# Early pieces in arrays of their own, first numbers from the corner, split last units, routes between dots: one change to an eight-core block kernel

## The chip, the cores and the metric

The kernel runs on the 8 cores of one Trainium2 chip. Each core computes 64 of the 512 tokens and nothing is exchanged. The metric is the device time of the slowest core, in microseconds (us); lower is better. Cores 0 to 3 are one die, cores 4 to 7 the other.

## The reference, cut to what matters

One block: differential attention and latent (MLA) attention, gated and merged, then a sparse feed-forward part called PEER. Its routing and its experts are what the end of the kernel works on:

```
q = einsum('bsd,dp->bsp', h, w_query).reshape(b, s, 8 heads, 2, 128)
scores = einsum('bshcp,hcnp->bshcn', q, sub_keys)
s1, i1 = top_k(scores[..., 0, :], 16);  s2, i2 = top_k(scores[..., 1, :], 16)
cand = s1[:, None] + s2[None, :]                # 16 x 16 sums per token and head
cidx = i1 * 128 + i2
top, pos = top_k(cand, 16);  eidx = cidx at pos;  gate = softmax(top)
a = gelu(h . u_table[eidx]);  out = sum over heads and 16 of gate * a * v_table[eidx]
```

So each token reads 8 heads x 16 experts, a row of u and a row of v each, 1024 float32 numbers a row.

## The kernel before

**Layout of the work.** Every core computes the keys of all 512 tokens and the queries of its own 64. The 128 partitions hold, in the PEER part, two halves of the heads for 64 tokens, so one gather of 128 rows serves one (head pair, rank) and is called a unit: 4 rounds x 16 ranks = 64 units. The table `experts` holds u and v side by side, 8 KB a row; a unit is 128 x 8 KB = 1.049 MB.

**The start.** SyncE (SP) issues loads in a fixed order: the first half tile of key weights, x piece 0, the second half tile, x piece 1, key tile 1, x pieces 2 to 4 (`load_x`, `load_keys`). The x pieces are column ranges of one array with rows of 16 KB, and the key tiles column ranges of an array with rows of 16 KB. ScalarE makes a rounded part of each chunk (`x_hi`, `w_hi`), VectorE the rest (`x_lo`, `w_lo`), and TensorE multiplies the parts chunk by chunk in `first_key_products`: tile 0 as its chunks come, tile 1 three steps behind it. Later key tiles, the own queries and the attention follow on TensorE in one written order. GpSimd (POOL) sums the squares of x meanwhile, and TensorE adds them over the partitions after key tile 3 (`sum_mm`).

**The middle.** `turn_probs` turns the probabilities of a tile: for the four differential tiles by a product with `diag`, a 128 x 128 matrix whose right half repeats the left; only the left 64 columns are read later.

**Routing.** `route(k)` runs on VectorE: `top16` of two score rows (maximum of 8, index, replace, maximum of 8, index), the 256 sums `cand`, `top16` of those, then `numbers_of`, which turns positions into expert numbers `chosen`. In round 0 number 0 is written right after the first indices (`best_numbered`), numbers 1 to 7 after the first 8 of `cand` (`numbered` 1) and numbers 8 to 15 at the end.

**Experts.** POOL issues unit i as an indirect DMA into one of `DEEP` = 8 ring slots, once its numbers stand and, from unit 8 on, once unit i - 8 has been summed. For each unit VectorE makes the dot of u with h2 (`dotted`), ScalarE the gelu and a scaled diagonal (`weighed`), TensorE two products of 512 columns into bank 7 (`summed`). `gates_of(k)` on VectorE makes the 16 gated diagonals of a round; it waits for `pick_exps(k)` on ScalarE. All queues run in the order written: VectorE does route(0), route(1), dot 0, gates_of(0), dots 1 and on, with `ROUTED_AT` = {8: 2, 22: 3} naming the dot ahead of which a route stands and `GATED_AT` the dot behind which gates_of stands. At the end VectorE adds bank 7 to x2 and SP stores the result.

## Time and profile before

| what | value |
|---|---|
| median of 3 runs | 435.15 us (434.63 to 435.64) |
| the profiled execution's own time | 436.27 us |
| span of the profile, slowest core (core 7) | 434.2 us |
| spans of the 8 cores | 428.0 to 434.2 us |
| TensorE matmul busy, of the span | 332.1 us, 76% |
| VectorE, ScalarE, POOL busy | 208.8, 145.6, 81.8 us |
| DMA moved | 125.06 MB |

The profile's times count from the first instruction of a core. A timeline row reads: start, duration, engine, line, operation, output <- input, shape, count, and in square brackets the idle time of the engine before it with what ended it. A row of a table of windows gives a stretch and in it the busy time (and number of records) of each engine, the granted TensorE clock as a share, the mean busy share of the 16 DMA engines and the GB/s they moved.

### The profile page before, as it was taken

The numbers are of one execution on the slowest core, as the hardware profiler recorded it, in microseconds if no ns is written. First come the engines' busy times: TensorE is split into PE (matmuls) and PEld (weight loads), VectorE is DVE, ScalarE is ACT, GpSimd is POOL, SyncE is SP. The second block draws the span as 40 slices with busy tenths as digits, with TensorE's granted clock in tenths as the row PEclk, the third lists the DMA queues.
The fourth block names the chain that finished last, engine by engine and source line by source line (L and its number), as shares of the span: only waits on it lengthen the run. The fifth ranks groups of instructions, "written<-read, shape, count | busy, mean of one in ns | idle before, by whom it ended". The sixth has DMA issues, their size and how long they took to land.

```text
span 434.2 us, 4377 instructions; the slowest of 8 cores (428.0 to 434.2 us)
## 1 busy us (share of the span) xinstructions
PE 332.1 (76%) x1550; PEld 162.4 (37%) x1550; DVE 208.8 (48%) x449; ACT 145.6 (34%) x331; POOL 81.8 (19%) x89
## 2 busy tenths in 40 slices
PE   1599999999999999999976652855266666666665
PEld 0477676777555477666643210200010101010100
DVE  2518433231687760012278699546953443434343
ACT  3533543443559652150211424311421212121211
POOL 0099000000000000000015060523052323232200
PEclk9999999999999999989997896755585555555556
DMA  7993899947392796999928999999999999999993
GB/s 164 275 345 136 276 286 279 386 160 285 117 338 127 254 328 242 341 337 297 326 106 254 309 337 344 345 341 341 346 338 309 343 343 348 341 346 340 335 330 126
DMA packets 15960, 125.06 MB, mean 288 GB/s; under 512 B 1823, under 2 KB 1951, under 8 KB 4292
## 3 DMA queue, kind: packets, MB, share of 16 engines
q0 software_dynamic: 9504, 68.16, 46.7%
q1 hardware_dynamic: 5996, 55.39, 37.7%
q10 hardware_dynamic: 440, 1.24, 1.0%
q8 instruction: 12, 0.20, 0.2%
q14 instruction: 8, 0.07, 0.1%
HBM read 124.52 MB, written 0.27 MB: 287 GB/s over the span
## 4 chain that ended last, share of the span: by engine, by line
PE 52%; DMA 29%; DVE 11%; issue 3%; ACT 3%; SPq 1%; POOL 0%; POOLq 0%; DVEq 0%; ACTq 0%
DMA ring<-in_experts,chosen 26%; PE wide_bank L443 15%; PE wide_bank L463 12%; PE wide_bank L839 4%; DVE region_c L1436 4%; PE wide_bank L688 3%; PE wide_bank L470 3%; PE wide_bank L478 3%; DMA ring<-in_xT 3%; PE wide_bank L514 2%; PE wide_bank L696 2%; PE wide_bank L536 1%; PE wide_bank L550 1%; PE wide_bank L534 1%; PE wide_bank L529 1%
## 5 line engine op out<-in xcount | busy, mean ns | idle before, releaser
L839 PE MATMUL wide_bank<-ring,region_c 128*64 128x512 f32 x256 | 111.3, 983 | 76.4 <-ACT region_c L849 75.8
L1436 DVE CUSTOM_DVE_ANT_0 region_c<-ring,wide_bank 128x1024 f32<-128x1024 f32 x64 | 78.1, 1221 | 82.5 <-DMA ring<-in_experts,chosen 80.8
L429 POOL DMA_INDIRECT ring<-in_experts,chosen x64 | 60.2, 940 | 304.6 <-DVE chosen L1397 177.6
L839 PEld LDWEIGHTS wide_bank<-ring,region_c 128*64 128x64 f32 x256 | 19.3, 194 | 167.2 <-ACT region_c L849 157.1
L1088 ACT ACTIVATE region_b<-region_b,small 128x1 f32<-128x1 f32 x64 | 18.8, 293 | 135.3 <-DVE region_b L1436 134.6
L463 PE MATMUL wide_bank<-x_part,w_part 128*128 128x512 f32 x216 | 51.9, 396 | 0.0
L463 PEld LDWEIGHTS wide_bank<-x_part,w_part 128*128 128x128 f32 x216 | 39.9, 188 | 10.8 <-issue 2.8
L1104 DVE TENSOR_TENSOR w_part<-ring,w_part 128x1024 fp32r<-128x1024 f32 x10 | 12.7, 1266 | 44.8 <-ACT w_part L849 44.8
L478 PE MATMUL wide_bank<-x_part,w_part 128*128 128x512 f32 x48 | 14.6, 465 | 14.4 <-ACT x_part L849 14.4
L443 PE MATMUL wide_bank<-ring,hoT 128*64 128x256 f32 x192 | 21.9, 381 | 0.0
L877 ACT ACTIVATE room_a<-wide_bank 128x512 f32<-128x512 f32 x18 | 10.7, 594 | 28.2 <-PE wide_bank L463 16.8
L478 PEld LDWEIGHTS wide_bank<-x_part,w_part 128*128 128x128 f32 x48 | 10.6, 229 | 17.9 <-issue 15.7
L849 ACT ACTIVATE w_part<-ring 128x1024 fp32r<-128x1024 f32 (+1 forms) x12 | 11.8, 987 | 15.2 <-DMA ring<-in_w 15.2
L443 PEld LDWEIGHTS wide_bank<-ring,hoT 128*64 128x64 f32 x192 | 13.5, 137 | 8.7 <-issue 2.3
L443 PE MATMUL wide_bank<-ring,region_b 128*64 128x256 f32 x128 | 15.6, 388 | 0.7 <-ACT region_b L849 0.6
L688 PE MATMUL wide_bank<-room_e,ring 128*128 128x256 f32 x64 | 14.5, 379 | 0.0
L470 PE MATMUL wide_bank<-ckv_part,uk_part 128*128 128x512 f32 x48 | 12.7, 407 | 0.0
L688 PEld LDWEIGHTS wide_bank<-room_e,ring 128*128 128x128 f32 x64 | 11.8, 190 | 1.4
L443 PE MATMUL wide_bank<-ring,logits 128*64 128x256 f32 x96 | 12.3, 419 | 0.0
L849 ACT ACTIVATE region_c<-room_a,region_b 128x64 f32<-128x64 f32 x32 | 11.1, 348 | 1.3 <-DVE room_a L1423 0.3
L849 ACT ACTIVATE region_c<-room_e,region_b 128x64 f32<-128x64 f32 x32 | 11.1, 348 | 1.0
L1317 DVE TENSOR_TENSOR logits<-wide_bank,rtotal 128x512 f32<-128x512 f32 x1 | 0.7, 692 | 22.1 <-PE wide_bank L713 22.1
(249 smaller groups left out, 400.8 us busy)
## 6 DMA issues: line engine op xcount, KB each, us to landing
ring<-in_w SPq DMA_DIRECT2D x14, 2048.0 KB, 13.7
ring<-in_w SPq DMA_DIRECT2D x2, 1536.0 KB, 11.9
ring<-in_w SPq DMA_DIRECT2D x2, 1152.0 KB, 9.7
ring<-in_xtok SPq DMA_DIRECT2D x1, 2048.0 KB, 10.1
region_a<-in_w SPq DMA_DIRECT2D x1, 2048.0 KB, 10.3
room_e<-in_w SPq DMA_DIRECT2D x1, 2048.0 KB, 15.8
room_b<-in_w SPq DMA_DIRECT2D x1, 2048.0 KB, 21.7
ring<-in_w SPq DMA_DIRECT2D x3, 512.0 KB, 11.1
```

The source lines that it names most:

```text
L429: nc.gpsimd.indirect_dma_start(pair_rows(i % DEEP), None, dram["experts"][:, :], bass.IndirectOffsetOnAxis(ap=chosen[:, i:i + 1], axis=0)) ...
L443: ins = mm(dest[g * OWN:(g + 1) * OWN, col:col + width], left(c, g), right[c][:, g * width:(g + 1) * width], start=(first and c == order[0 ...
L463: last = mm(dest, w_part[k % 2][a][:, c * P:(c + 1) * P], x_part[b][:, c, :], start=(c == 0 and n == 0), stop=(c == DC - 1 and n == 2))
L470: last = mm(dest, uk_part[a][:, c, col:col + P], ckv_part[b][c], start=(c == 0 and n == 0), stop=(c == RC - 1 and n == 2))
L478: return mm(bank[2 + k], w_part[k][a][:, c * P:(c + 1) * P], x_part[b][:, c, :], start=start, stop=stop)
L688: last = mm(dest[:, k * 256:(k + 1) * 256], x_tok[b][:, c * P:(c + 1) * P], weightT[:, b, :], start=(b == 0), stop=(b == TB - 1))
L839: last = mm(bank[7][g * OWN:(g + 1) * OWN, :], weighted_eye[:, i % DIAGS, :], expert_rows(1, i % DEEP)[:, g * HALF:(g + 1) * HALF], start= ...
L849: return nc.scalar.activation(dest, source, ACT.Copy, scale=scale)
L877: nc.scalar.activation(squares[:, n % 4, :], source, ACT.Square).then_inc(k_sq, 1)
L1088: nc.scalar.activation(gelu[:, i:i + 1], dots[:, i:i + 1], ACT.Gelu, scale=small[:, 6:7]).then_inc(gelued, 1)
L1104: v.tensor_tensor(w_part[k % 2][1][:], key_weights(k), w_part[k % 2][0][:].bitcast(F32), ALU.subtract).then_inc(w_lo, 1)
L1436: v.tensor_tensor_reduce(product, expert_rows(0, i % DEEP), h2_rows, 1.0, 0.0, ALU.mult, ALU.add, dots[:, i:i + 1]).then_inc(dotted, 1)
```

## The change

Nine edits:

1. Each x piece (`x0` to `x4`) and each of the first key tiles (`keys0`, `keys512`, `keys1024`, ...) is an array of its own in DRAM, with no gaps between its rows. The bytes are the same.
2. SP issues x pieces 2 and 3 ahead of key tile 1.
3. `LAG` = 6: key tile 1 follows tile 0 by six steps rather than three, and its parts are made after chunk 5 rather than after chunk 1.
4. `sum_mm` stands behind the first product of own queries.
5. `diag` and its product have 64 columns rather than 128.
6. In round 0 the 8 best sums come from the 8 x 8 corner of the sums (the best 8 of 256 sums of sorted values always lie there), before the second 8 of each score row are looked for. Numbers 1 to 7 follow from it, and `cand` starts `top16` at its third step.
7. Route 1 stands ahead of dot 4, route 2 of dot 12, route 3 of dot 24; `pick_exps(0)` stands behind the scores of round 2 on ScalarE, the others between the units.
8. Units 62 and 63 are two indirect DMAs each, first the u rows, then the v rows, with numbers of their own (`last_rows`).
9. A unit is summed by four products of 256 columns into two banks; the last add and the store are done by halves.

```diff
-ROUTED_AT = {8: 2, 22: 3}
-GATED_AT = {0: 0, 3: 1, 11: 2, 25: 3}
+ROUTED_AT = {4: 1, 12: 2, 24: 3}
+GATED_AT = {0: 0, 7: 1, 15: 2, 27: 3}
...
+LAG = 6
...
-                sp.dma_start(ring[0][:, cols], dram["xT"][:, cols]).then_inc(x_in[n], 16)
+                sp.dma_start(ring[0][:, cols], dram[f"x{n}"][:, :]).then_inc(x_in[n], 16)
...
-                sp.dma_start(ring[1][:, a:b], dram["w"][1][:, a:b]).then_inc(signal, 16)
+                sp.dma_start(ring[1][:, a:b], dram[f"keys{a}"][:, :]).then_inc(signal, 16)
...
+                if i < UNITS - LAST:
+                    nc.gpsimd.indirect_dma_start(
+                        pair_rows(i % DEEP), None, dram["experts"][:, :],
...
+                    pool.wait_ge(last_numbered, 2)
+                    for table, landed_rows in enumerate((rows_in[i % DEEP], last_v_in[n])):
+                        nc.gpsimd.indirect_dma_start(
+                            expert_rows(table, i % DEEP), None, dram["experts"].rearrange("n (t d) -> (n t) d", t=2),
...
-                    c = step - 3
+                    c = step - LAG
...
-                    last = (mm(dest, part, diag[:, a % 2, :], start=True, stop=True) if a < DA_TILES
+                    last = (mm(dest[:, 0:OWN], part, diag[:, a % 2, :], start=True, stop=True) if a < DA_TILES
...
-            pe.wait_ge(x_summed, 1)
-            mm(bank[0], ones[:], x_sum[:], start=True, stop=True).then_inc(sum_mm, 1)
             pe.wait_ge(own_normed, DC)
             pe.wait_ge(rowed, 2)
             pe.wait_ge(*landed("qa0"))
             halves(bank[6], own_half, slot("qa0", DC), every).then_inc(qa_mm, 1)
 
+            pe.wait_ge(x_summed, 1)
+            mm(bank[0], ones[:], x_sum[:], start=True, stop=True).then_inc(sum_mm, 1)
...
+                if i >= UNITS - LAST:
+                    pe.wait_ge(last_v_in[i - (UNITS - LAST)], 16)
+                for half in range(2):
+                    for g in range(2):
+                        at = g * HALF + half * 256
+                        last = mm(bank[SUM_BANKS[half]][g * OWN:(g + 1) * OWN, 0:256], weighted_eye[:, i % DIAGS, :],
+                                  expert_rows(1, i % DEEP)[:, at:at + 256], start=(i == 0), stop=(i == UNITS - 1))
+                    if half == 0 and i == UNITS - 1:
+                        last.then_inc(half_summed, 1)
...
-            pick_exps(0)
-            pick_exps(1)
+                if k == 2:
+                    pick_exps(0)
...
+                    chain(v.max(best[:, 0, 0:EARLY], cand_corner))
+                    chain(v.max_index(pos[:, 0, 0:EARLY], best[:, 0, 0:EARLY], cand_corner))
+                    numbers_of(0, 0, EARLY, 3, EARLY)
                     top16(*found, range(2, 5))
...
             route(0)
-            route(1)
             dve.wait_ge(h2_spread, 1)
```

On SP, at the very start, these loads stood in a row before (in_w is key weights, in_xT is x):

```order
L346 DMA ring<-in_w 128x512
L343 DMA ring<-in_xT 128x512
L346 DMA ring<-in_w 128x512
L343 DMA ring<-in_xT 128x512
L346 DMA ring<-in_w 128x1024
L343 DMA ring<-in_xT 128x1024 x3
```

And now:

```order
L353 DMA ring<-in_keys 128x512
L350 DMA ring<-in_x 128x512
L353 DMA ring<-in_keys 128x512
L350 DMA ring<-in_x 128x512
L350 DMA ring<-in_x 128x1024 x2
L353 DMA ring<-in_keys 128x1024
L350 DMA ring<-in_x 128x1024
```

Key tile 1 has moved behind x pieces 2 and 3.

On VectorE, inside route(0), the numbers 1 to 7 (the last row) stood behind the second indices of the score rows and behind work on all 256 sums before:

```order
L1361 MAX_INDEX top_i<-top,region_a 128x8 x2
L1400 CAST top_f<-top_i 128x32
L1401 TENSOR_TENSOR region_a<-top 128x256
L1353 MAX best<-region_a 128x8
L1355 MAX_INDEX pos<-best,region_a 128x8
L1369 TENSOR_SCALAR half_i<-pos 128x8
L1370 TENSOR_SCALAR half_i<-pos 128x8
L1371 CAST half_f<-half_i 128x2x8
L1372 TENSOR_TENSOR region_c<-half_f,consts 128x2x128
L1374 TENSOR_TENSOR region_c<-region_c,top_f 128x2x128
L1376 TENSOR_REDUCE region_b<-region_c 128x2x8
L1379 SCALAR_TENSOR_TENSOR chosen<-region_b 128x7
```

Now they stand ten instructions behind number 0 (the second row):

```order
L1422 CAST top_f<-top_i 128x2x8
L1423 SCALAR_TENSOR_TENSOR chosen<-top_f 128x1
L1428 TENSOR_TENSOR region_a<-top 128x64
L1431 MAX best<-region_a 128x8
L1432 MAX_INDEX pos<-best,region_a 128x8
L1394 TENSOR_SCALAR half_i<-pos 128x8
L1395 TENSOR_SCALAR half_i<-pos 128x8
L1396 CAST half_f<-half_i 128x2x8
L1398 TENSOR_TENSOR region_c<-half_f,consts 128x2x8x8
L1400 TENSOR_TENSOR region_c<-region_c,top_f 128x2x8x8
L1402 TENSOR_REDUCE region_b<-region_c 128x2x8
L1405 SCALAR_TENSOR_TENSOR chosen<-region_b 128x7
```

The replace, the second maxima and the second indices of the score rows have moved behind the last of these rows.

On VectorE, at the end of route(0) (first row: numbers 8 to 15), route(1) followed at once before:

```order
L1379 SCALAR_TENSOR_TENSOR chosen<-region_b 128x8
L1353 MAX top<-region_a 128x8 x2
L1355 MAX_INDEX top_i<-top,region_a 128x8 x2
L1357 MATCH_REPLACE region_a<-top,region_a 128x128 x2
L1359 MAX top<-region_a 128x8 x2
```

Now dot 0 (the two ISA rows) and gates_of(0) follow:

```order
L1405 SCALAR_TENSOR_TENSOR chosen<-region_b 128x8
L1471 ISA region_c,region_b<-ring,wide_bank 128x1024
L1471 ISA region_b 128x1
L1455 TENSOR_REDUCE gate_sum<-region_b 128x1
L1456 RECIPROCAL gate_sum<-gate_sum 128x1
L1457 TENSOR_SCALAR region_b<-region_b,gate_sum 128x16
L1459 TENSOR_TENSOR room_a<-consts,region_b 128x1024
```

Route(1) has moved behind dot 3.

## Rows read from the trace of the kernel before

**Rows 1.** The page: its first line.
```profile
span 434.2 us, 4377 instructions; the slowest of 8 cores (428.0 to 434.2 us)
```

**Rows 2.** Windows of core 7 in the expert stage.
```profile
226.00:230.00 4.00, 3.93 (x40) 2.46 (x38) 3.70 (x14) 0.38 (x1) 2.59 (x3) 1.00 0.18 47
230.00:234.00 4.00, 0.69 (x2) 0.29 (x2) 3.78 (x20) 0.47 (x1) 3.15 (x4) 0.83 0.93 326
234.00:246.00 12.00, 7.54 (x50) 4.51 (x50) 8.00 (x23) 3.98 (x10) 0.94 (x1) 0.77 0.98 289
246.00:254.00 8.00, 6.03 (x20) 1.53 (x20) 7.40 (x14) 2.76 (x10) 3.75 (x4) 0.79 0.99 340
300.00:400.00 100.00, 59.48 (x130) 9.97 (x132) 48.80 (x99) 23.29 (x68) 30.56 (x33) 0.53 0.99 339
```

**Rows 3.** Timeline of core 7: the last unit, the last add and the store.
```profile
427.26 1.22 DVE L1436 CUSTOM_DVE_ANT_0 region_c<-ring,wide_bank 128x1024 f32<-128x1024 f32 x1 [1.23 <-DMA ring<-in_experts,chosen]
...
429.25 1.72 PE L839 MATMUL wide_bank<-ring,region_c 128*64 128x512 f32 x4 [0.49 <-ACT region_c L849]
431.02 0.69 DVE L1441 TENSOR_TENSOR region_b<-region_b,wide_bank 128x512 f32<-128x512 f32 x1 [2.53 <-PE wide_bank L839]
431.74 0.35 SPq L394 DMA_DIRECT2D out<-region_b  x1
```

**Rows 4.** Timeline of core 7: POOL issues units 0 and 1.
```profile
221.56 1.03 POOL L429 DMA_INDIRECT ring<-in_experts,chosen  x1 [177.60 <-DVE chosen L1397]
...
226.87 0.98 POOL L429 DMA_INDIRECT ring<-in_experts,chosen  x1 [4.28 <-DVE chosen L1379]
```

**Rows 5.** Timeline of core 7 at the start: x chunks, first key products, what follows them.
```profile
17.20 11.79 PE L478 MATMUL wide_bank<-x_part,w_part 128*128 128x512 f32 x43 [4.64 <-ACT x_part L849]
19.71 0.72 ACT L849 ACTIVATE x_part<-ring,consts 128x512 fp32r<-128x512 f32 x1 [0.70 <-DMA ring<-in_xT]
...
28.92 1.02 PE L559 MATMUL wide_bank<-onehot,relb 33*4 33x512 f32 x2
```

**Rows 6.** Windows 2 to 14 us: core 7, then core 6.
```profile
2.00:14.00 12.00, 2.81 (x5) 1.34 (x5) 3.64 (x10) 3.49 (x6) 0.00 (x0) 1.00 0.93 195
2.00:14.00 12.00, 3.94 (x8) 2.37 (x9) 5.67 (x13) 5.57 (x8) 0.00 (x0) 1.00 0.99 299
```

**Rows 7.** Windows of core 7, TensorE alone, in the first key products.
```profile
17.00:21.00 4.00, 3.80 (x9) 1.00 1.09 324
21.00:25.00 4.00, 4.00 (x19) 1.00 1.02 327
```

**Rows 8.** Timeline of core 6: end of the first products, unit 0.
```profile
24.32 1.02 PE L559 MATMUL wide_bank<-onehot,relb 33*4 33x512 f32 x2
...
217.77 1.03 POOL L429 DMA_INDIRECT ring<-in_experts,chosen  x1 [178.14 <-DVE chosen L1397]
```

**Rows 9.** Timeline of core 7: products with diag, weight loads of one-column products.
```profile
139.07 1.16 PE L550 MATMUL wide_bank<-diag,logits 128*128 128x128 f32 x8
...
214.71 0.53 PEld L821 LDWEIGHTS wide_bank<-small,consts 128*128 128x128 f32 x4
```

**Rows 10.** Timeline of core 7: end of route(0), scores, first dot, first sum, unit 8.
```profile
230.01 0.17 DVE L1379 SCALAR_TENSOR_TENSOR chosen<-region_b 128x8 uint32<-128x8 f32 x1
...
237.27 0.38 ACT L849 ACTIVATE region_a<-wide_bank 128x256 f32<-128x256 f32 x1 [2.66 <-PE wide_bank L802]
...
239.70 1.22 DVE L1436 CUSTOM_DVE_ANT_0 region_c<-ring,wide_bank 128x1024 f32<-128x1024 f32 x1
...
243.30 0.38 ACT L849 ACTIVATE region_a<-wide_bank 128x256 f32<-128x256 f32 x1 [0.76 <-PE wide_bank L802]
...
246.21 5.35 PE L839 MATMUL wide_bank<-ring,region_c 128*64 128x512 f32 x16 [2.96 <-ACT region_c L849]
...
248.96 0.94 POOL L429 DMA_INDIRECT ring<-in_experts,chosen  x1 [13.79 <-PE wide_bank L839]
```

**Rows 11.** Timeline of core 7: an instruction of numbers_of on 256 elements.
```profile
225.06 0.43 DVE L1372 TENSOR_TENSOR region_c<-half_f,consts 128x256 f32<-128x256 f32 x1
```

More of the change, by code:

```diff
@@ L189, in program @@
     q = room_d[:, 2 * T:].rearrange("p (j n) -> p j n", n=MLA_QK)
-    qnT, diag = sb("qnT", [P, PAIRS, P]), sb("diag", [P, 2, P])
+    qnT, diag = sb("qnT", [P, PAIRS, P]), sb("diag", [P, 2, OWN])
     with ExitStack() as alias:
@@ L351, in _ @@
             load_x(1)
+            load_x(2)
+            load_x(3)
             load_keys(D, 2 * D, ka_in[0])
-            for n in range(2, len(X_PIECES)):
-                load_x(n)
+            load_x(4)
             sp.dma_start(hoT[:], dram["x_ownT"][:, :, :]).then_inc(own_in, 16)
@@ L391, in _ @@
             sp.dma_start(room_b[:], dram["w"][len(STREAM) + 5][:, :]).then_inc(query_in[2], 16)
-            sp.wait_ge(finished, 1)
-            sp.dma_start(out[:, :], merged).then_inc(stored, 16)
-            sp.wait_ge(stored, 16)
+            for half in range(2):
+                cols = slice(half * 256, (half + 1) * 256)
+                sp.wait_ge(finished, half + 1)
+                sp.dma_start(out[:, cols], merged[:, cols]).then_inc(stored, 16)
+            sp.wait_ge(stored, 32)
         @block.gpsimd
@@ L478, in product @@
                     return mm(bank[2 + k], w_part[k][a][:, c * P:(c + 1) * P], x_part[b][:, c, :], start=start, stop=stop)
-                for step in range(DC + 3):
+                for step in range(DC + LAG):
                     if step < DC:
@@ L837, in _ @@
                 pe.wait_ge(rows_in[i % DEEP], 16 * (i // DEEP + 1))
-                for g in range(2):
-                    last = mm(bank[7][g * OWN:(g + 1) * OWN, :], weighted_eye[:, i % DIAGS, :],
-                              expert_rows(1, i % DEEP)[:, g * HALF:(g + 1) * HALF], start=(i == 0),
-                              stop=(i == UNITS - 1))
+                if i >= UNITS - LAST:
+                    pe.wait_ge(last_v_in[i - (UNITS - LAST)], 16)
+                for half in range(2):
+                    for g in range(2):
[4 more added lines that the diff above has]
+                        last.then_inc(half_summed, 1)
                 last.then_inc(summed, 1)
@@ L910, in _ @@
                     half_of_first(1, w_hi)
-                if c == 1:
+                if c == LAG - 1:
                     weights_hi(1)
@@ L1187, in _ @@
                     half_of_first(1, w_hi, w_lo)
-                if c == 1:
+                if c == LAG - 1:
                     weights_lo(1)
@@ L1439, in _ @@
                     gates_of(GATED_AT[i])
-            dve.wait_ge(summed, UNITS)
-            v.tensor_tensor(merged, x2, bank[7], ALU.add).then_inc(finished, 1)
+            for half, (signal, count) in enumerate(((half_summed, 1), (summed, UNITS))):
+                cols = slice(half * 256, (half + 1) * 256)
+                dve.wait_ge(signal, count)
+                v.tensor_tensor(merged[:, cols], x2[:, cols], bank[SUM_BANKS[half]][:, 0:256], ALU.add).then_inc(finished, 1)
 def shape_constants(core):
@@ L1537 @@
               "rel_bias": a["rel_bias"], "experts": np.concatenate([a["peer_u"][0], a["peer_v"][0]], axis=1)}
+    shared.update({f"x{n}": np.ascontiguousarray(xT[:, start:end].reshape(P, -1)) for n, (start, end) in enumerate(X_PIECES)})
+    for start, end in ((0, HALF), (HALF, D), (D, 2 * D), (2 * D, 3 * D), (3 * D, 4 * D)):
+        shared[f"keys{start}"] = np.ascontiguousarray(w[1][:, start:end])
     ffn = by_half(np.repeat(a["ffn_norm"][0][None], OWN, axis=0))
```

68 lines of the change are left out of this document (41 added, 27 removed).

## The prediction, made before the changed kernel had run

> **What bounds the kernel now.** I read the page's first line, then windows by stage. The slowest core's span is 434.2 us [rows 1]; the profiled execution took 436.27 us, 2.07 more, and lies 1.12 above the median of 435.15. The sum is made against 436.27 and carried over to the median.
>
> The windows of the expert stage show its bound: from 300 to 400 us the DMA engines are 0.99 busy at 339 GB/s while TensorE works 59.48 of 100 us [rows 2]. A unit of 1.049 MB takes 1.049/339 = 3.09 us; the four products of the last unit take 1.72 us [rows 3]. So from unit 0 on the experts' bytes set the pace, and an edit pays there only if it starts them earlier, closes a gap in them, or shortens what follows the last byte. In the windows of 226 to 230 us they move at 47 GB/s [rows 2]: unit 0 is issued at 221.56, unit 1 only at 226.87 [rows 4]. The last dot starts at 427.26, the store is issued at 431.74 [rows 3], and the span ends at 434.2: 6.9 us after the last landing.
>
> Ahead of unit 0 TensorE sets the time. It waits 4.64 us for ScalarE's `x_part`, which waited for x, and runs 43 products from 17.20 to 28.92 us [rows 5].
>
> **The change part by part.**
>
> *Start: order and `LAG` (edits 2, 3).* Key tile 1 is 128x1024 float32, 0.52 MB; at core 7's 195 GB/s [rows 6] it holds up x pieces 2 and 3 by 2.7 us. The last x piece still comes behind the same bytes: its first chunk is taken up by ScalarE at 19.71 [rows 5], ready at 20.4. What TensorE must do after that is 3 products each of chunks 6 and 7, one late one and tile 1's 24: 31. In the windows TensorE ran 9 records in its first 4 us and 19 in the next 4 [rows 7], so 0.21 us each once warm: 31 x 0.21 = 6.5, at 0.24 with some waits 7.4, ending at 27 to 27.9 instead of 28.92. If it comes out of an idle stretch again, 9 of the 31 take 4 us and 22 take 4.6: end at 29.1, a loss of 0.2. I take 1.0, bounds -0.5 and 1.9.
>
> *Start: arrays of their own (edit 1).* From 2 to 14 us core 7 gets 195 GB/s and core 6 299 [rows 6], with the DMA engines 0.93 and 0.99 busy at both rates: so what they read or write holds them up, not a lack of loads. Whether the 16 KB rows have part in it no row shows. Below: 0. Above: core 7 draws level with core 6, whose first products end at 24.32 [rows 8] against 28.92: 4.60. The rows speak nearer to 0, since core 6 reads the same layout at 299; I take 1.0 for the slow core of a pair, 0.3 for the other. The Trainium skill ("DMA: Bandwidth & Descriptors", section "Latency and other measured facts") says that tiles read with power-of-two row pitches from 512 KiB up lose bandwidth and that they should lie contiguously; our pitch is far smaller. By its rule applied here anyway core 7 would gain most of the 4.60, which is rival 1 below.
>
> *Carrying it to the end.* Core 7 is 4.60 late at L559 and 3.79 at unit 0 (221.56 against 217.77) [rows 4, 8]: 82% gets through. At the end the pair shares memory: a unit takes 3.09 us with both running, and the last landings, core 7 alone, are 1.22 + 1.23 = 2.46 apart [rows 3]. If the pair starts L apart, its slow core ends 64 x 3.09 + L x (2 - 3.09/2.46) behind the start of the fast one; each us of less lag is worth 0.74. Fast core 1.0 + 0.3 = 1.3 earlier, lag 0.7 less: 0.82 x (1.3 + 0.52) = **1.5**.
>
> *`sum_mm` (edit 4).* 0: one product moved behind others on TensorE, whose result is needed later; if TensorE came early it would wait on POOL's `x_sum`. Should it wait, the own queries are already done.
>
> *`diag` (edit 5).* Eight products with `diag` take 1.16 us, 0.145 each [rows 9]; four tiles hold 32, 4.6 us, so halving would give at most 2.3. But each loads 128 columns of weights (the probabilities), which the edit leaves. Four products of one column at 214.71 have weight loads of 0.53 us, 0.13 each [rows 9], so with next to nothing behind them they still come 0.13 apart. I take 32 x half of 0.015 = **0.2**, bounds 0 and 0.5 (the 0.015 per product). The Trainium skill ("TensorE: Matmul & The Clock Gate", section "LDWEIGHTS (loading the stationary operand)") gives a load's time as columns/1.2 ns, 107 ns for 128 columns whatever is multiplied; by it, too, this edit gains next to nothing.
>
> *Corner (edit 6).* Unit 1 now waits for ten small operations behind number 0, each between 0.17 [rows 10] and the 0.43 us of a 256-element one [rows 11]; at a mean of 0.24, 2.4 us instead of 5.31. It is issued 2.9 us earlier and the gap at 226 to 230 closes. But the ring takes 8 units. Before, units 1 to 7 are 7.34 MB: 1.30 by 234, 3.47 more by 246, and the remaining 2.57 at 340 GB/s last until 253.5 [rows 2]. Unit 8 is issued at 248.96, behind the first sum [rows 10], and brings bytes 3.1 later (unit 1: 226.87 to 230), at 252.1: 1.4 to spare. After, the 7.34 MB end at 250.6, while the first sum hardly moves: it waits for gates_of(0), so for `pick_exps(0)`, so for the score copies of round 2 on ScalarE (237.27 and, for the next round, 243.30 [rows 10]), which do not move. I give it 0.5, since `pick_exps(1)` is gone from before it. Unit 8 then brings bytes at 251.6: DMA is dry for 1.0, and core 7 gains 1.9. A core without that late score copy gains up to 2.9. I take **2.2**; bounds 0 (the dry stretch grows to 2.9) and 2.9.
>
> *Routes between dots (edit 7).* 0, hidden by the eight units in flight. Check: copy of round 2 ends 237.65, exp of the same shape 0.38, gates_of(0) one operation like a dot (1.22) and four of 0.17: 239.9. Dots 1 to 3 end at 243.6, route 1 takes as long as before (230.01 to 239.70 [rows 10]), 9.7, and dot 4 ends at 254.5. From the end of a dot to the end of its sum are 431 - 428.5 = 2.5 us [rows 3], so unit 12 is issued at 257.1 and brings bytes at 260.2 to 260.5. Units 8 to 11 last from 251.6 to 264.0. 3.5 us to spare. Queued behind route 1 on VectorE are dots 4 to 11, and POOL's units 12 on wait for their sums; this is where a late score copy would hurt (rival 4).
>
> *Last units and halves (edits 8, 9).* The u rows of unit 63 are half its bytes, so the last dot can start 1.23 us before the last byte. Before, 1.99 us pass from landing to the products (427.26 to 429.25 [rows 3]); now 0.76, saving 1.2. Four products of 256 columns for two of 512 cost the same columns; the half add and half store overlap the other half: 0.69/2 for the add and about 0.2 for a smaller last transfer. **1.7**, bounds 1.2 and 2.0. Two more issues on POOL (about 1 us each, like those of [rows 4]) stand in its waiting time.
>
> *Sum.* 1.5 + 0.2 + 2.2 + 1.7 = 5.6: 436.27 becomes 430.7, the median 435.15 becomes **429.5**.
>
> **Rivals.** (1) *The rows' layout was what held the slow cores back.* Then the slow core gains 4.60 by edit 1 more than its partner: 0.82 x (1.3 + 0.74 x 4.6) = 3.9 at the start, 8.0 in all, 427.1. For it: four of eight cores are slow in one and the same layout; against: the other four are not. 0.2. (2) *The ring gives the corner back.* The first sum comes as late as before or later, unit 8 with it, and the bytes stop instead at 250: 5.6 - 2.2 = 3.4, 431.7. For it: the score copy sits ahead of it, 2.66 idle [rows 10]. 0.15. (3) *The start gives nothing*, because TensorE starts cold after its gap or waits for `x_part` as before: 4.1, 431.0. 0.12. (4) *Slower: route 1 in the way of dot 4.* If the scores of round 2 come so late that route 1 starts later than its 3.5 us to spare plus the 5.6 gained, 9.1 us late, the kernel loses; at 12 us late 435.15 - 5.6 + 8.5 = 438.1. The copy was 2.66 us late in this trace [rows 10], so 9.1 is far off. 0.05. (5) *Nothing gained*: 0.03. The forecast keeps 0.45; its own range is 428 to 431.
>
> **Range and chances.** What a measurement of this kernel can tell from no change is 0.2%, 0.9 us, so 434.3 to 436.0. From 426.0 (rival 1 with the upper bounds of the tail) to 432.5 (rival 2 with half the start missing) holds the forecast and most of rivals 1 to 3. Faster 0.92, same 0.03, slower 0.05.
>
> **What would show it.** L559 on core 7 at 27 to 28 us and 2 to 14 us at little over 195 GB/s; at 24 to 25 us and near 299, rival 1; at 28.9, rival 3. Unit 1 issued about 2.4 us behind unit 0 with no slack window between them. Unit 8's issue less than 1 us earlier against unit 0 than before, and 1 us without DMA ahead of its bytes; if 2.9 long, rival 2. Dot 4 behind route 1 with the DMA engines at 0.98 and more throughout. `diag` products still 0.12 or more apart. From the last landing of v rows to the span's end 5.2 us instead of 6.9. The prediction is wrong if the experts' rate itself changes, since 1% of 64 x 3.09 is 2 us and no term holds it.

## The result

| kernel | median us | lowest to highest |
|---|---|---|
| before | 434.89 | 433.94 to 435.64 (4 runs) |
| changed | 430.41 | 430.04 to 430.96 (4 runs) |

Ratio 0.9897, 95% interval 0.9880 to 0.9914: faster by 4.48 us, where 5.6 had been forecast (429.5, range 426.0 to 432.5). The profiled execution of the changed kernel took 430.96 us; that of the kernel before, 436.27, was its slowest on record. Core 7 is the last in both profiles. In most executions of the second group of experiments below, two or more cores took some 24 us longer than the others, and its times and ratios use only executions in which none did (undisturbed ones below).

The page's first line of the changed kernel:

```profile
span 429.2 us, 4902 instructions; the slowest of 8 cores (421.5 to 429.2 us)
```

**The start.** Timeline of TensorE on core 7, changed kernel (columns as in [rows 5]); L579 and L549 are what L559 and L529 were, L490 is L470:

```profile
24.01 1.02 PE L579 MATMUL wide_bank<-onehot,relb 33*4 33x512 f32 x2
...
118.09 2.68 PE L490 MATMUL wide_bank<-ckv_part,uk_part 128*128 128x512 f32 x6 [2.57 <-issue]
120.70 1.64 PE L657 MATMUL wide_bank<-room_d,ones 64*128 64x512 f32 x2
122.27 1.08 PE L549 MATMUL wide_bank<-region_b,room_c 128*64 128x512 f32 x4
```

The same stretch in the kernel before:

```profile
119.68 1.64 PE L470 MATMUL wide_bank<-ckv_part,uk_part 128*128 128x512 f32 x6
121.24 1.12 PE L637 MATMUL wide_bank<-room_d,ones 64*128 64x512 f32 x2
122.29 1.08 PE L529 MATMUL wide_bank<-region_b,room_c 128*64 128x512 f32 x4
```

The first products of core 7 end 4.91 us earlier (24.01 against 28.92, [rows 5]); rival 1 had said 4.60. At 122.3 us nothing of it is left. TensorE comes to L490 early, idles 2.57 us, and then takes 2.68 us for what took 1.64. Two rows of ScalarE's timeline show why, first the changed kernel's, then that of before; they copy the weights `uk`:

```profile
107.67 2.00 ACT L874 ACTIVATE uk_part<-ring 128x1024 fp32r<-128x1024 f32 x2 [9.97 <-DMA ring<-in_w]
```

```profile
109.25 1.06 ACT L849 ACTIVATE uk_part<-ring 128x1024 fp32r<-128x1024 f32 x1 [7.37 <-DMA ring<-in_w]
```

Those weights come only 1.58 us earlier, and on them hangs the chain on VectorE and ScalarE for which L490 waits: on every core whose TensorE waits there, in all the traces, L490 starts 10.4 us behind the first copy of `uk`. What follows the idle stretch runs at a granted clock of 0.57 (the window of 118 to 122 us below), so mostly at 1.2 GHz instead of 2.4.

Core 7 is not the only one. In six other traces of the changed kernel and its variants eight cores show the same: TensorE waits 1.8 to 2.3 us at L490, runs at half clock behind it, and needs 3.1 us more from there to unit 0 than the other cores. In six of these seven traces the slowest core of the chip is one of them. Waits of 1.9 to 2.6 us on six more cores were followed by no such fall, and no row says what decides. The kernel with edits 1 to 3 alone, whose longest wait there is 1.47 us, shows no fall in its trace.

**Windows of core 7**, changed kernel, to be held against [rows 2, 6]:

```profile
2.00:14.00 12.00, 4.92 (x10) 3.15 (x11) 5.90 (x14) 5.86 (x9) 0.00 (x0) 1.00 0.95 270
118.00:122.00 4.00, 3.91 (x8) 2.12 (x8) 3.47 (x9) 2.72 (x6) 0.00 (x0) 0.57 0.96 315
226.00:230.00 4.00, 1.13 (x12) 0.46 (x8) 2.02 (x5) 0.00 (x0) 2.81 (x3) 1.00 1.04 301
234.00:237.00 3.00, 3.00 (x20) 1.86 (x18) 1.87 (x5) 0.49 (x2) 0.00 (x0) 0.50 0.95 289
246.00:248.00 2.00, 2.00 (x12) 1.18 (x10) 1.86 (x8) 0.00 (x0) 1.07 (x2) 0.50 0.54 225
248.00:250.00 2.00, 1.61 (x16) 0.76 (x12) 1.90 (x5) 0.00 (x0) 1.73 (x2) 0.98 0.49 90
300.00:400.00 100.00, 58.38 (x258) 24.29 (x260) 49.79 (x106) 23.47 (x68) 30.05 (x33) 0.55 0.99 337
```

From 2 to 14 us core 7 gets 270 GB/s instead of 195. The gap at 226 to 230 is closed (301 instead of 47 GB/s), and another has opened: from 246 to 250 the DMA engines are half idle. From 300 to 400 us the rate is 337 instead of 339 GB/s, 0.6% lower.

**The corner.** POOL on core 7, units 0, 1 and 8:

```profile
218.76 1.03 POOL L440 DMA_INDIRECT ring<-in_experts,chosen  x1 [178.73 <-DVE chosen L1423]
221.24 0.98 POOL L440 DMA_INDIRECT ring<-in_experts,chosen  x1 [1.45 <-DVE chosen L1405]
...
246.66 0.94 POOL L440 DMA_INDIRECT ring<-in_experts,chosen  x1 [17.18 <-PE wide_bank L863]
```

Unit 1 follows unit 0 by 2.48 us instead of 5.31 [rows 4], but unit 8 by 27.90 instead of 27.40 [rows 10]. What it waits for, in the timeline of the other engines of core 7:

```profile
231.65 0.47 ACT L874 ACTIVATE region_a<-wide_bank,small 128x256 f32<-128x256 f32 x1 [7.54 <-remote]
234.24 5.39 PE L463 MATMUL wide_bank<-room_b,region_b 128*64 128x256 f32 x32
234.50 0.38 ACT L874 ACTIVATE region_a<-wide_bank 128x256 f32<-128x256 f32 x1 [1.22 <-PE wide_bank L822]
...
239.69 0.47 ACT L874 ACTIVATE region_a<-wide_bank,small 128x256 f32<-128x256 f32 x1 [4.69 <-PE wide_bank L463]
...
244.25 5.36 PE L863 MATMUL wide_bank<-ring,region_c 128*64 128x256 f32 x32 [2.47 <-ACT region_c L874]
```

ScalarE takes up round 2's query only after 7.54 us without work (the profile writes "remote" and names no instruction), the scores are copied at 234.50, the gates stand at 236.9. Yet the first sum starts at 244.25: on ScalarE the three copies of round 3 (from 239.69) stand ahead of the first `weighed`, and they wait for round 3's query products. Those are the 32 that start at 234.24; they take 5.39 us at a granted clock of 0.50 up to 237 us, behind TensorE's idle stretch, where they take 3.62 us at 1.00 on core 1, whose scores are not late.

Measured from unit 0, the scores of round 2 are copied on core 7 at 15.7 us in both kernels (core 1 in both: 10.6). What has moved is round 3: its last copy stands at 23.1 us instead of 21.7. In the changed kernel TensorE's products for round 2's scores also wait for a later point of route(0) than before (`shifted` rather than `numbered`). That holds nothing up: VectorE has passed it at 224.95, and the scores come late in the kernel before too.

**`diag` and the tail**, timeline of core 7:

```profile
139.04 1.11 PE L570 MATMUL wide_bank<-diag,logits 128*128 128x64 f32 x8
...
423.28 1.22 DVE L1471 CUSTOM_DVE_ANT_0 region_c<-ring,wide_bank 128x1024 f32<-128x1024 f32 x1 [1.22 <-DMA ring<-in_experts,last_rows]
426.09 0.85 DVE L1478 TENSOR_TENSOR region_b<-region_b,wide_bank 128x256 f32<-128x256 f32 x2 [1.58 <-PE wide_bank L863]
```

Eight `diag` products take 1.11 us instead of 1.16 [rows 9]. From the last dot to the end of the span are 5.92 us instead of 6.94 [rows 3], and that dot now starts on the u rows. Windows of core 7 around the last bytes, first of the kernel before, then of the changed one:

```profile
426.00:427.00 1.00, 0.52 (x4) 0.21 (x4) 0.03 (x2) 0.64 (x2) 0.00 (x0) 0.50 0.16 66
```

```profile
423.00:424.00 1.00, 1.00 (x6) 0.50 (x6) 0.72 (x1) 0.00 (x0) 0.00 (x0) 0.50 0.24 94
```

In quarters of a us the rate falls away at 426.25 before and at 423.25 now. So the last dot started 1.0 us after the bytes had stopped, and now starts as they stop; from there to the end of the span pass 5.9 us instead of 8.0.

What follows the last dot depends on the granted clock of the last products as well. In the two traces of the kernel before it is 7.1 to 7.2 us on cores at 0.50 and 6.3 at 1.00; in the three of the changed kernel 6.6 to 6.9 at 0.50 and 5.7 to 5.8 at 1.00. That is some 0.5 us less at either clock. The mean over all cores is 0.9 us less, since more cores of the changed kernel are above 0.50 there (17 of 24, against 6 of 16).

Core 7's 5.0 us of span, in one sum: unit 0 comes 2.80 earlier (218.76 against 221.56), unit 8 behind it 0.50 later, from unit 8 to the last dot 1.68 shorter (176.62 against 178.30, of which some 1.2, the half unit, are the split), from there to the end 1.02. The 2.80 are not the change's, as the second trace of the kernel before shows below.

### The profile page after: what moved, and what is told of

It is laid out like the page before. It is cut to its first block, busy times and chain, and to the rows that moved or that the text cites. A ratio compares the mean times of both kernels' runs of the same rounds, so it can differ in the third digit from the quotient of the medians.

```text
span 429.2 us, 4902 instructions; the slowest of 8 cores (421.5 to 429.2 us)
## 1 busy us (share of the span) xinstructions
PE 327.6 (76%) x1806; PEld 189.5 (44%) x1806; DVE 210.1 (49%) x455; ACT 147.9 (34%) x333; POOL 83.4 (19%) x91
## 4 chain that ended last, share of the span: by engine, by line
PE 52%; DMA 27%; DVE 9%; ACT 5%; issue 4%; another core or an unknown queue 2%; POOL 2%; SPq 0%; ACTq 0%; POOLq 0%
DMA ring<-in_experts,chosen 21%; PE wide_bank L463 15%; PE wide_bank L483 9%; PE wide_bank L863 5%; DMA ring<-in_experts,last_rows 4%; PE wide_bank L708 3%; PE wide_bank L498 3%; PE wide_bank L490 3%; DVE region_c L1471 2%; DMA ring<-in_x 2%; PE wide_bank L534 2%; PE wide_bank L716 2%; DVE hoT L1223 1%; POOL ring L440 1%
## 5 line engine op out<-in xcount | busy, mean ns | idle before, releaser
L863 PE MATMUL wide_bank<-ring,region_c 128*64 128x256 f32 x512 | 107.6, 577 | 77.1 <-ACT region_c L874 73.0
L440 POOL DMA_INDIRECT ring<-in_experts,chosen x62 | 58.2, 939 | 300.7 <-DVE chosen L1423 178.7
L863 PEld LDWEIGHTS wide_bank<-ring,region_c 128*64 128x64 f32 x512 | 46.8, 199 | 137.7 <-ACT region_c L874 108.2
L902 ACT ACTIVATE room_a<-wide_bank 128x512 f32<-128x512 f32 x18 | 10.7, 594 | 23.9 <-PE wide_bank L483 14.1
L874 ACT ACTIVATE w_part<-ring 128x1024 fp32r<-128x1024 f32 (+1 forms) x12 | 11.8, 987 | 15.3 <-DMA ring<-in_w 10.0
L490 PE MATMUL wide_bank<-ckv_part,uk_part 128*128 128x512 f32 x48 | 13.8, 433 | 2.6 <-issue 2.6
L490 PEld LDWEIGHTS wide_bank<-ckv_part,uk_part 128*128 128x128 f32 x48 | 9.1, 200 | 7.7 <-issue 5.0
L463 PEld LDWEIGHTS wide_bank<-ring,region_b 128*64 128x64 f32 x128 | 9.0, 137 | 5.6 <-issue 1.7
## 6 DMA issues: line engine op xcount, KB each, us to landing
ring<-in_w SPq DMA_DIRECT2D x2, 1152.0 KB, 10.6
```

What stands on the lines that cost most here:

```text
L440: nc.gpsimd.indirect_dma_start(pair_rows(i % DEEP), None, dram["experts"][:, :], bass.IndirectOffsetOnAxis(ap=chosen[:, i:i + 1], axis=0)) ...
L463: ins = mm(dest[g * OWN:(g + 1) * OWN, col:col + width], left(c, g), right[c][:, g * width:(g + 1) * width], start=(first and c == order[0 ...
L490: last = mm(dest, uk_part[a][:, c, col:col + P], ckv_part[b][c], start=(c == 0 and n == 0), stop=(c == RC - 1 and n == 2))
L863: last = mm(bank[SUM_BANKS[half]][g * OWN:(g + 1) * OWN, 0:256], weighted_eye[:, i % DIAGS, :], expert_rows(1, i % DEEP)[:, at:at + 256], ...
L874: return nc.scalar.activation(dest, source, ACT.Copy, scale=scale)
L902: nc.scalar.activation(squares[:, n % 4, :], source, ACT.Square).then_inc(k_sq, 1)
```

## The experiments

Kernels of one group ran on one chip beside the kernel before, which took 434.6, 438.2 and 434.5 us in groups 1, 2 and 3. Ratios to it:

| group | kernel | median us | ratio, 95% interval |
|---|---|---|---|
| 1 | changed, again | 431.10 | 0.9907 (0.9887 to 0.9927) |
| 1 | edit 1 undone | 432.26 | 0.9941 (0.9928 to 0.9955) |
| 1 | edits 2, 3 undone | 431.97 | 0.9930 (0.9913 to 0.9947) |
| 1 | edit 6 undone | 431.38 | 0.9922 (0.9896 to 0.9948) |
| 2 | units 0, 1 summed early | 430.78 (2 of 8 runs) | 0.9829 (0.9810 to 0.9848) |
| 2 | two gathers in flight | 434.71 (2 of 7 runs) | 0.9919 (0.9879 to 0.9959) |
| 2 | edits 8, 9 undone | 434.69 (1 of 6 runs) | 0.992, no interval |
| 2 | edit 7 undone | none (0 of 8 runs) | none |
| 3 | changed, again | 430.00 | 0.9895 (0.9874 to 0.9915) |
| 3 | units 0, 1 summed early | 429.10 | 0.9871 (0.9850 to 0.9892) |
| 3 | before with edits 1 to 3 | 433.04 | 0.9968 (0.9948 to 0.9987) |
| 3 | before, again | 433.60 (1 run) | none |

Since which core of a pair (0 and 1, 2 and 3, ...) is late differs from execution to execution, I also read from each trace the length of the expert stage per pair: from the issue of unit 0 to the last dot, the mean of the pair's two cores. Each such length is of one trace; among the changed kernel's own three traces the pairs of one kind differ by 1.6 to 2.1 us.

**The changed kernel twice more**

> The changed kernel once more, as the measure for the runs beside it. Both theories: 1.0% below the kernel before (0.988 to 0.992). Open, and to be read from its trace: whether the granted clock between 184 and 204 us is 1.00 again on all cores (then it belongs to the change) or falls to 0.81 on some as in the trace before (then it is a matter of the execution); and whether cores 4 to 7 again wait 4 to 5 us for round 2's scores, cores 0 to 3 not.

> The changed kernel again, measure for the runs beside it: 0.989 to 0.992 of the kernel before. Granted clock 1.00 from 184 to 204 us on all cores if that belongs to the change; the dry stretch of the DMA engines near 248 us on the four cores of one die.

Measured 0.9907 and 0.9895. The granted clock was 1.00 from 184 to 204 us on all cores. The late scores of round 2 are there each time on all four cores of one die and on none of the other: dies 1, 0 and 1 in the three traces of the changed kernel. Where they are late, they are copied 15.3 to 15.8 us behind unit 0, dot 1 comes at 17.6 to 18.2 us and unit 8 at 26.8 to 28.0; on the other die these are 10.6, 12.9 and 20.5 to 21.4. In the kernel before it is four cores of one die too, with the scores at 13.8 to 15.8 us in both traces. The length of the expert stage is 203.3 to 204.9 us on the pairs of the late die (mean 204.2) and 201.0 to 203.1 on the others (202.4).

**Edit 1 undone**

```diff
-                sp.dma_start(ring[0][:, cols], dram[f"x{n}"][:, :]).then_inc(x_in[n], 16)
+                sp.dma_start(ring[0][:, cols], dram["xT"][:, cols]).then_inc(x_in[n], 16)
...
-                sp.dma_start(ring[1][:, a:b], dram[f"keys{a}"][:, :]).then_inc(signal, 16)
+                sp.dma_start(ring[1][:, a:b], dram["w"][1][:, a:b]).then_inc(signal, 16)
```

> Edit 1 undone: x and the key tiles are column ranges of the arrays with 16 KB rows again, all else as changed. Theory A (the layout sets the slow cores' early rate): 2 to 14 us on the slow core of each pair falls back from near 300 to about 200 GB/s and its first products end 3 to 4 us later, at 27 to 28 us instead of 24.0; since 4.2 of the 4.9 us are lost again at 115 to 122 us, unit 0 is issued only 0 to 2 us later and the kernel is 0 to 2 us slower. Theory B (the order of the loads and LAG did it): the first products end within 1 us of 24.0 and the time stays.

Windows of its cores 0 and 1:

```profile
2.00:14.00 12.00, 5.12 (x11) 3.24 (x12) 5.77 (x14) 5.86 (x9) 0.00 (x0) 1.00 0.92 242
2.00:14.00 12.00, 3.68 (x8) 2.57 (x9) 5.29 (x13) 5.57 (x9) 0.00 (x0) 1.00 0.94 232
```

Six of eight cores get 228 to 242 GB/s, the two others 297 and 299. The later cores of the four pairs end their first products at 28.7 us in the mean (27.8 to 29.5); in the changed kernel, in the same group, at 24.0, all eight cores with 265 to 282 GB/s. Theory A holds in this trace: the layout sets the rate. The time goes up by 0.34%, 1.5 us: a third of the 4.7.

**Edits 2 and 3 undone**

```diff
-LAG = 6
+LAG = 3
...
-            load_x(2)
-            load_x(3)
             load_keys(D, 2 * D, ka_in[0])
-            load_x(4)
+            for n in range(2, len(X_PIECES)):
+                load_x(n)
...
-                if c == LAG - 1:
+                if c == 1:
```

> Edits 2 and 3 undone: key tile 1 ahead of x pieces 2 and 3, tile 1's products three steps behind; the arrays of their own stay. Theory A (layout): rate stays near 300 GB/s on both cores of a pair and the first products end at 24 to 25 us; time within 0.5 us of the changed kernel. Theory B (order and LAG): they end at 27 us or later on the slow cores. The prediction's term for these edits was 1.0 us at the first products.

The rates stay (270 to 280 GB/s); the later cores' first products end at 25.3 us in the mean instead of 24.0. The order and `LAG` are worth that 1.2 there, near the forecast's 1.0, and 0.23%, 1.0 us, in the time; the interval overlaps that of the changed kernel, so the 1.0 is likely, not shown.

**Edits 1 to 3 alone**

> The kernel before with edits 1 to 3 alone. The first products end at 23 to 25.5 us on all cores (before: 24.2 to 28.9). The prediction's term is 1.5 us (0.9966 of the kernel before); the reading of the undone arrays is 0 to 2 us, since the slower core of a pair loses up to 4 us again at 115 to 122 us. If the fall of the granted clock to 0.81 at 184 to 204 us shows here, a later edit removed it; if not, it is these edits or the execution.

0.9968, 1.4 us of 434.5 (0.6 to 2.3); the forecast's term was 1.5. The later cores' first products end at 23.9 us in the mean, 5.1 earlier than in the second trace of the kernel before (29.0); at the row that stood at 122.3 us on core 7 they are 2.9 earlier (119.8 against 122.7), at unit 0 2.9 (216.4 against 219.3). So a good half of the lead passes there, not 82%. The earlier cores of the pairs end their first products 0.15 us earlier and issue unit 0 1.1 us earlier. By the prediction's rule for the shared memory that would make 2.4 us at the end (1.1 + 0.74 x 1.8, the lag being 2.4 instead of 4.2), and 1.4 were measured. Nor do the parts add up: undone one at a time in the changed kernel, edit 1 is worth 1.5 and edits 2 and 3 are worth 1.0, together 2.5.

**The kernel before, a second trace**

> The kernel before once more, for a second trace. If the granted clock falls below 0.9 between 184 and 204 us again on some cores, the fall belongs to the kernel before; if it stays 1.00, to the execution. One core of each pair at 195 to 230 GB/s from 2 to 14 us if the slow start belongs to the kernel; late scores of round 2 on the cores of one die, perhaps the other one.

Windows of its core 7, then from its timeline the row that stood at 122.3 us and unit 0:

```profile
2.00:14.00 12.00, 2.81 (x5) 1.34 (x5) 3.46 (x10) 4.00 (x6) 0.00 (x0) 1.00 0.92 207
188.00:192.00 4.00, 4.00 (x38) 2.58 (x34) 1.19 (x4) 3.44 (x10) 0.00 (x0) 1.00 1.01 319
...
123.91 1.08 PE L529 MATMUL wide_bank<-region_b,room_c 128*64 128x512 f32 x4
...
220.51 1.03 POOL L429 DMA_INDIRECT ring<-in_experts,chosen  x1 [177.12 <-DVE chosen L1397]
```

And windows of core 7 in the first trace of the kernel before:

```profile
184.00:188.00 4.00, 4.00 (x32) 2.60 (x32) 0.86 (x2) 0.84 (x4) 0.00 (x0) 0.85 1.01 311
188.00:192.00 4.00, 4.00 (x30) 2.34 (x28) 1.01 (x3) 3.85 (x7) 0.00 (x0) 0.81 0.96 303
```

The two windows behind these, up to 200 us, read 0.81 as well. From 188 to 192 us 30 products run at a clock of 0.81, 38 at 1.00. The fall was that execution's: the second trace of the same kernel has none, nor has any undisturbed core of the kernels below. From the row at 122 to 124 us to unit 0 core 7 takes 99.3 us in the first trace, 96.6 in the second and 96.5 in the changed kernel, so the fall cost it 2.7 us (estimated from the clock: 16 us x 0.18 = 2.9). So the 2.80 us by which unit 0 of core 7 came earlier, all gained behind 122.3 us, are this and not the change. The slow start, one core of each pair at 196 to 224 GB/s and the other at 271 to 318, is the kernel's.

**Edit 6 undone**

```diff
-                    pe.wait_ge(shifted, 1)
+                    pe.wait_ge(numbered, 1)
...
-                    chain(v.max(best[:, 0, 0:EARLY], cand_corner))
-                    chain(v.max_index(pos[:, 0, 0:EARLY], best[:, 0, 0:EARLY], cand_corner))
-                    numbers_of(0, 0, EARLY, 3, EARLY)
                     top16(*found, range(2, 5))
...
+                    top16(*found, range(2))
+                    numbers_of(k, 0, EARLY, 4, TOPK)
+                    top16(*found, range(2, 5))
```

> Edit 6 undone: numbers 1 to 7 of round 0 come from all 256 sums again, 5.3 us behind number 0. Theory A (the ring gives it back on cores 4 to 7, where the scores of round 2 come late and unit 8 with them): unit 8's issue moves by less than 1 us, the dry stretch of DMA around 248 us on core 7 vanishes, and the time changes by less than 0.8 us; on cores 0 to 3 the expert bytes end up to 2.5 us later. Theory B (the prediction): 2.2 us slower.

Core 1, on the die with the late scores, units 0 and 8:

```profile
220.71 1.03 POOL L440 DMA_INDIRECT ring<-in_experts,chosen  x1 [180.53 <-DVE chosen L1423]
...
245.10 1.17 POOL L440 DMA_INDIRECT ring<-in_experts,chosen  x1 [10.79 <-PE wide_bank L863]
```

Its window there, and behind it that of core 1 in the changed kernel of the same group, which also has the late scores:

```profile
240.00:250.00 10.00, 5.29 (x32) 2.93 (x32) 9.37 (x36) 3.83 (x10) 4.09 (x4) 0.83 0.99 319
```

```profile
240.00:250.00 10.00, 6.14 (x40) 3.26 (x36) 9.22 (x23) 4.95 (x11) 4.75 (x5) 0.83 0.65 228
```

Without the corner unit 8 comes 24.4 us behind unit 0 on this core and 22.5 to 23.2 on the other three of its die, not 27.5 to 28: the corner does not leave unit 8 where it was, as theory A had it, it makes it 3.6 to 5.0 us later there. The scores of round 2 are late on this die without the corner too, but less: copied 12.4 to 15.0 us behind unit 0 instead of 15.3 to 15.8. On the other die unit 8 comes at 20.5 to 21.4 us with and without it. The expert stage of the late die's pairs is 203.1 us without the corner and 203.6 with it, in the same group; on the other die it is 204.6 without and 202.4 with. So by one trace of each the corner gives 2.2 us on the die with prompt scores, of up to 2.9 that the prediction gave such a core, and takes 0.5, within the spread of such lengths, where they are late and 1.9 had been forecast. In the time it is 0.15%, 0.7 us; the intervals overlap.

**Two gathers in flight**

```diff
                 if i >= DEEP:
                     pool.wait_ge(summed, i - DEEP + 1)
+                elif i >= 2:
+                    pool.wait_ge(rows_in[i - 2], 16)
```

> The changed kernel, but unit i is issued only when unit i - 2 has landed for i from 2 to 7, so that at most two gathers stand in the queue until then. Theory A (TensorE and ScalarE wait at round 2's scores since what they fetch stands behind the gathers in the queue): on the die with the late scores dot 1 comes at 13 to 15 us behind unit 0 instead of 17.6 to 18.1, and unit 8 at 22 to 24 instead of 27.5 to 28. Theory B (the late scores have nothing to do with how many gathers are queued): dot 1 stays at 17.6 us or more. The time itself may go either way by 1 us, since the gathers may leave small gaps.

POOL's unit 0, then ScalarE and VectorE on core 7:

```profile
213.72 1.03 POOL L442 DMA_INDIRECT ring<-in_experts,chosen  x1 [174.48 <-DVE chosen L1425]
...
222.13 0.47 ACT L876 ACTIVATE region_a<-wide_bank,small 128x256 f32<-128x256 f32 x1 [3.07 <-PE wide_bank L465]
226.61 1.22 DVE L1473 CUSTOM_DVE_ANT_0 region_c<-ring,wide_bank 128x1024 f32<-128x1024 f32 x1
```

Dot 1 comes 12.9 us behind unit 0 on all eight cores, and the copy of round 2's query waits 3.07 us for its product and not 7.54 for something unseen. In each of the other traces one die had late scores; here none. This speaks for theory A: what makes the scores late stands behind the gathers. It is one trace, and what it is that stands there no row names. Unit 8 comes at 25.6 to 27.3 us, not at the 22 to 24 expected: units 2 to 7 each wait for a landing, and unit 8 stands behind unit 7 on POOL (on core 7 at 239.31, right behind unit 7 at 238.10). At 0.9919 the kernel is 0.8% faster than the kernel before and no gain on the changed one (0.9895 to 0.9907 on other chips).

**Units 0 and 1 summed early**

```diff
+                if k == ROUNDS - 1:
+                    for i in range(FRONT):
+                        sum_unit(i)
                 key_scores(k)
...
+                if k == ROUNDS - 1:
+                    for i in range(FRONT):
+                        weigh_unit(i)
                 query_out(k)
```

The first part stands on TensorE, the second on ScalarE; `FRONT` = 2.

> The changed kernel with units 0 and 1 weighed on ScalarE ahead of round 3's query copy and summed on TensorE between round 3's query and its scores. Theory A (on the die where round 2's scores come late, unit 8 waits for the first sum, and that for round 3's four copies and their products): there unit 8 is issued 23 to 25 us behind unit 0 instead of 27.5 to 28, the dry stretch of DMA goes, and the kernel gains 1.5 to 2.5 us on the changed one (0.984 to 0.988 of the kernel before); on the other die unit 8 moves by under 1 us, little else. Theory B (what unit 8 waits for is hidden or given back by the shared memory): same time as the changed kernel within 0.5 us.

> The kernel with units 0 and 1 weighed and summed ahead of round 3's scores, beside the changed kernel on one chip. Theory A (the dry stretch is what the corner gave back, on whichever die the scores come late): 1.5 to 3 us faster than the changed kernel, no dry stretch on any core. Theory B (its ratio of 0.983 was the other chip's): within 0.8 us of the changed kernel.

In the third group, core 7 (late scores in both kernels), POOL's unit 0 and unit 8, then its window, and behind them the same window of core 7 in the changed kernel:

```profile
220.22 1.03 POOL L441 DMA_INDIRECT ring<-in_experts,chosen  x1 [179.71 <-DVE chosen L1438]
...
242.26 0.93 POOL L441 DMA_INDIRECT ring<-in_experts,chosen  x1 [11.34 <-PE wide_bank L843]
```

```profile
240.00:250.00 10.00, 5.31 (x48) 2.94 (x44) 9.37 (x36) 2.78 (x9) 3.73 (x4) 1.00 0.99 326
```

```profile
240.00:250.00 10.00, 5.47 (x36) 2.91 (x32) 9.34 (x34) 4.02 (x11) 3.83 (x4) 0.83 0.77 275
```

Unit 8 comes 22.0 us behind unit 0 instead of 27.9, and the DMA engines no longer run dry on any core. On the die with prompt scores it comes at 15.6 us instead of 20.6 to 21.3, where less than 1 us had been expected, with no gap there to close. The expert stage of the late die's pairs shrinks from 204.6 to 200.8 us; that of the others is 203.0, 202.0 in the changed kernel (they had no gap to close), and they are now the longer ones. The slowest core of the trace, core 4, is one of two that lost 3.1 us to the low clock behind L490, ahead of all this. The kernel's median is 0.9 us below the changed kernel's in the same group, less than the 1.5 to 3 expected, and the two intervals overlap; in the second group its ratio is 0.9829, from two executions. It is the fastest kernel here, clear of the kernel before in both groups; that it beats the changed one by 0.9 us is likely, not proved.

**Edits 8 and 9 undone**

One indirect DMA for each unit again, two products of 512 columns into bank 7 for each, one add and one store.

> Edits 8 and 9 undone: last units whole, sums of 512 columns in one bank, one add and one store. The prediction's term: 1.7 us slower than the changed kernel; the trace of core 7 has 2.2 (the landing of the last v rows to the end 4.7 instead of 6.9). Expected 1.5 to 2.3 us slower, about 0.9945 of the kernel before; rival: the whole tail's gain is in the noise of which core is last, under 0.8 us.

**Edit 7 undone**

```diff
-ROUTED_AT = {4: 1, 12: 2, 24: 3}
-GATED_AT = {0: 0, 7: 1, 15: 2, 27: 3}
+ROUTED_AT = {8: 2, 22: 3}
+GATED_AT = {0: 0, 3: 1, 11: 2, 25: 3}
...
-                if k == 2:
-                    pick_exps(0)
+            pick_exps(0)
+            pick_exps(1)
...
             route(0)
+            route(1)
```

> Edit 7 undone: route 1 right behind route 0, routes 2 and 3 ahead of dots 8 and 22, both first exps behind the scores of round 3. The prediction's term is 0 for it. Expected by the traces: unit 8 waits for gates_of(0), which comes later; on the die with early scores unit 8 is issued about 23.7 us behind unit 0 instead of 20.5 to 21.3 and the corner's 1.9 us are lost there; on the other die about the same 27.4. So 0 to 2 us slower. Rival: unchanged within 0.5 us, since the slowest core sits on the die with late scores.

With whole last units one execution is undisturbed: 434.69 us, 0.992 of the kernel before, where 0.9945 had been expected. Against the changed kernel's ratios in the other groups (0.9895 to 0.9907) that makes the tail worth 0.5 to 1.1 us; against the kernel with units 0 and 1 summed early on the same chip it is 3.9 us slower, 3.0 if the early sums are worth 0.9. The changed kernel itself did not run on that chip, so the times leave the tail between 0.5 and 3.0. The rows say more. With whole last units 6.9 us pass from the last dot to the end of the span, the mean of the four undisturbed cores; with split ones 6.1, the mean of the eight cores of the early-sums trace. With the 1.2 us of the half unit that the dot no longer waits for, the tail is worth some 2.0 (an estimate).

With the routes at their old places there is no time. On the cores that were not among the longer ones unit 8 comes 23.3 us behind unit 0 instead of 20.5 to 21.4 on the die with prompt scores, and 28.5 to 28.6 instead of 26.8 to 28.0 on the late one. On the prompt die the ring still holds bytes at 23.3, so the term can stay near 0 there; on the late die it may not, and no time shows either.

## Why the prediction was right, and where it was not

**Right as a whole**: 4.5 us of 5.6, inside the range. But the start's term held by luck, the corner's fell short for a reason that the prediction had taken as fixed, and the tail's has rows for it but hardly a time. The four terms as measured, 1.4, 0.2, 0.7 and some 2 from rows, come to about the 4.5 that the whole gained; as the start's own parts do not add up, this sum proves nothing.

- *Start, 1.5.* Measured 1.4 by edits 1 to 3 alone. The steps were off and made up for each other. Separate arrays bring the slow core not 1.0 but 4.7 us (rival 1's mechanism): 195 becomes 270 GB/s, and no core is slow any more at the start. The fast cores gain 0.1 us at their first products, not 1.3. And the share carried through is not 82%: the pair's two cores, now level at 24 us, are 2.4 us apart again at 122 us in the kernel with edits 1 to 3 alone, since the loads up to `uk` favour one of them (it copies `uk` 2.1 to 3.0 us earlier). The 82% was read from a lag between two cores of one trace; the second trace of the kernel before has 4.2 at 122 us, so more than half of such a lag is not the first products' lag carried on, but made anew. With all nine edits one or two cores also lose up to 3.1 us to a low clock behind L490. No term held this; what part of the start's gain it takes in the changed kernel, no run separates. The Trainium skill ("DMA: Bandwidth & Descriptors", "Latency and other measured facts") advises to pad the rows or to lay tiles out contiguously where the row pitch is a large power of two; at a pitch of 16 KB this case shows it too, 228 to 242 GB/s on six of eight cores against 265 to 282 on all.
- *`sum_mm`, 0.* No run undoes edit 4.
- *`diag`, 0.2.* 0.05 us per eight products, 32 of them: 0.2. The rows show how small it is; that the unchanged weight loads keep it so is argued, not tested.
- *Corner, 2.2.* Mis-sized: 0.7 us in the time. The step that failed is that the score copies "do not move" and the first sum comes 0.5 us earlier. On the die with late scores the last copy of round 3, which holds the first `weighed` back on ScalarE, moved from 21.7 to 23.1 us behind unit 0 on core 7. The sum moved with it, and unit 8 came 0.5 us later instead (27.90 for 27.40); the DMA engines ran half dry from 246 to 250, some 2 us in sum where 1.0 was forecast. By one trace of each kernel that is rival 2 there in full. On the other die the step holds, and the corner gave 2.2 by one trace of each. The run without the corner shows that the corner makes the scores themselves later on the late die, which the prediction did not consider.
- *Routes, 0.* Not contradicted, not timed. The forecast has unit 8 wait for gates_of(0), and with the routes at their old places it comes 2 to 3 us later on the prompt die.
- *Tail, 1.7.* The mechanism holds by the rows: the last dot no longer waits 1.0 us behind the last bytes, and the halves save 0.5 us at equal clock, near the forecast's 1.2 and 0.55. Core 7 has some 2.1, since its last products also ran at a higher clock. From the last v rows, if they land half a unit (1.23 us) behind the u rows, 4.7 us pass to the end (423.28 + 1.23 = 424.5, an estimate) instead of 6.9; the sign named was 5.2. In the time it is known only to lie between 0.5 and 3.0.
- *The base.* 436.27 was an execution with a fallen clock at 184 to 204 us, 1.1 above the median. The difference of the two profiled executions, 5.3, overstates the change, whose medians lie 4.5 apart.

## What to carry to other kernels

When an issue is pulled forward into a ring, the gain lasts only if what frees the first slot is pulled forward too; list every engine's queue ahead of that release, and do not take its times as fixed when the ring fills earlier. A lead gained early is only worth what the next shared transfer lets through, and a lead that makes TensorE wait can cost clock behind the wait; the lag between two cores of one trace does not measure what is let through, a run with that edit alone does. Look at a second trace of the kernel before, before a fallen clock or a late core is taken as the kernel's.

## What the runs showed of the hardware

- Two cores of a pair reading column ranges of arrays with 16 KB rows got 195 to 232 GB/s on the slower one and up to 318 on the other; with each piece contiguous, all cores got 249 to 282.
- With eight gathers issued without waiting for a landing, all four cores of one die, now die 0 and now die 1, copied round 2's scores 4.7 to 5.2 us later than the other die in the changed kernel (3.2 to 5.2 in the kernel before, 1.8 to 4.4 without the corner); with at most two in flight none did, in one trace.
- A wait of 2.57 us on TensorE was followed by a window at a granted clock of 0.57, which cost it another 1.56 us (2.68 for 1.64 and 1.64 for 1.12), so that the wait cost 4.1. On eight cores of six other traces waits of 1.8 to 2.3 us were followed by a fall that cost 3.1 us; on six cores waits of 1.9 to 2.6 us were not.
- The granted clock fell to 0.81 to 0.86 for 16 us on cores 6 and 7 in one execution, and to 0.83 to 0.86 for 4 to 8 us on cores 0 to 3, and did not in a second of the same kernel.
